# Output projection to feed-forward norm as one 30-beat pipeline, with the scan-first service order in the delta net

### What does this kernel compute?

```python
h = rms_norm(x, g_mix_pre); proj = h @ w_in
attn_o = window_attention(...)          # 8 heads, +-128 tokens, rotary, sink
dn_o   = gated_deltanet(...)            # 4 heads, both directions, gated norm
mix = concat([attn_o, dn_o]) @ w_out                    # "oproj"
x = x + rms_norm(mix, g_mix_post)
hq = rms_norm(x, g_cross_pre)                           # "norm_b"
kv = rms_norm(mem, g_mem) @ w_ckv                       # 256 memory tokens
q  = hq @ w_cq                                          # 4 heads of 256
p  = softmax(q k^T / 16); c = (p v) @ w_co              # "cross", "co"
x = x + rms_norm(c, g_cross_post)
f = swiglu(rms_norm(x, g_ffn_pre), w_gate_up, w_down)   # width 2816
x = x + rms_norm(f, g_ffn_post)
```

### What was edited?

1. The memory norm and the cross attention's keys and values become a stage "mem" between the input projection and the window attention. Their results stay in the on-chip memory through the attention and the delta net; in exchange the delta net's buffers Dx, D2 and eg go from two to one and kqg from four to three.
2. In the delta net, every engine serves the open units at step 11 or later (scan and norm) first, the oldest first, and then the others, the youngest first. The exponential of the cumulative gate and the products that use it (kqg) move from step 1 to step 5. `w_out` and `w_cq` are requested near the last unit instead of behind the stage.
3. oproj, norm_b, the cross queries, cross, co and norm_d become one stage "mid" of 30 beats. In a beat tile g is projected, tile g-1 normed and transposed, query block g-5 made, scores g-7 taken, softmax and values g-8 done, tile g-12 put through `w_co`, and g-13 transposed for the feed-forward stage. Scores now stand with queries on the partitions, so the probabilities are transposed on TensorE and the sums come from ScalarE's accumulation. The first gate/up weights and most of `w_dn` are loaded inside the stage.

```diff
         Ltab = A.alloc("Ltab", [108, 32, 128], BF16)
         Rtab = A.alloc("Rtab", [108, 512], BF16)
         A.release("g_", "g3", "gr", "gx", "gy", "gxs", "gTs", "gtot", "spx", "spa", "alb", "dtb", "ab")
-        dn_oT = A.alloc("dn_oT", [128, 4, S_LEN], BF16, top=True)
-        Dx = [A.alloc("Dx%d" % i, [128, 512], F32) for i in range(2)]
-        D2 = [A.alloc("D2%d" % i, [128, 512], F32) for i in range(2)]
-        eg = [A.alloc("eg%d" % i, [128, 512], F32) for i in range(2)]
+        Dx = A.alloc("Dx0", [128, 512], F32)
+        D2 = A.alloc("D20", [128, 512], F32)
+        eg = A.alloc("eg0", [128, 512], F32)
         qkb = [A.alloc("qkb%d" % i, [128, 4, 128], BF16) for i in range(4)]
         Mb = [A.alloc("Mb%d" % i, [128, 4, 128], BF16) for i in range(2)]
-        kqg = [A.alloc("kqg%d" % i, [128, 4, 2, 128], BF16) for i in range(4)]
+        kqg = [A.alloc("kqg%d" % i, [128, 4, 2, 128], BF16) for i in range(3)]
...
+        MB = 30
+        def on(g, off):
+            return 0 <= g - off < 16
+        TSEQ = []
+        for g in range(MB):
+            TSEQ += [(k_, g - o_) for k_, o_ in (("t3", 13), ("tp", 8), ("t2", 1)) if on(g, o_)]
+        TNO = {x: i for i, x in enumerate(TSEQ)}
         def pool_ep(pool, k, tmp, xin, xout):
...
                     ins = pe.matmul(out=pb_[:, 0:144], lhsT=hT[:, c, TS[t]], rhs=wsl[0][:, c, 0:144], start=c == 0, stop=c == 7)
                 ins.then_inc(tk_mm, 1)
             pe.wait_ge(tk_mm, NT)
+            pe.sem_inc(ph["pe"], 1)
+            begin(pe, "mem")
+            pe_norm(pe, "c", 2, norm_c_mem)
+            k = 0
...
+                    for c in range(8):
+                        ins = pe.matmul(out=bank(k % 8)[:, 0:256], lhsT=wsm[q4][:, c, nn * 128:(nn + 1) * 128], rhs=memT[:, c, :], start=c == 0, stop=c == 7)
+                    ins.then_inc(kv_mm, 1)
+                    k += 1
+            for q4 in range(2):
+                pe.wait_ge(d_wm0 if q4 == 0 else d_wm1, 32)
+                for mt in range(2):
+                    pe.wait_ge(kv_a, k - 7)
+                    for c in range(8):
...
+        def pe_mid(pe):
+            def tbank(kind, i):
+                n = TNO[(kind, i)]
+                if n:
+                    pe.wait_ge(m_te, n)
+            for g in range(MB):
+                if on(g, 12):
+                    c_ = g - 12
+                    if c_ == 0:
+                        pe.wait_ge(d_wco, 32)
+                    pe.wait_ge(m_oc, 4 * (c_ // 4) + 4)
+                    if c_:
+                        pe.wait_ge(m_s2, c_)
+                    for c in range(8):
+                        for hf in range(2):
+                            ins = pe.matmul(out=bank(2 + hf), lhsT=mixT[:, c, TS[c_]], rhs=wco[:, c, CS[hf]], start=c == 0, stop=c == 7)
+                    ins.then_inc(m_c, 1)
+                if on(g, 13):
+                    t = g - 13
+                    pe.wait_ge(m_h2, t + 1)
+                    tbank("t3", t)
+                    for c in range(8):
+                        ins = pe.transpose(out=bankb(7)[:, c, :], in_=hb2[t % 2][:, TS[c]], identity=identb)
+                    ins.then_inc(m_t3, 1)
+                if on(g, 5):
+                    u = g - 5
+                    if u == 0:
+                        pe.wait_ge(d_wcq, 16)
+                    pe.wait_ge(m_te, TNO[("t2", 4 * (u // 4) + 3)] + 1)
+                    if u:
+                        pe.wait_ge(m_qv, u)
+                    mid_q(pe, u, 0)
+                if on(g, 8):
+                    u = g - 8
+                    pe.wait_ge(m_pn, u + 1)
+                    tbank("tp", u)
+                    for mt in range(2):
+                        for i in range(4):
+                            ins = pe.transpose(out=bankb(7)[:, 4 * mt + i, :], in_=Pb[u % 2][:, i, TS[mt]], identity=identb)
+                    ins.then_inc(m_tp, 1)
+                if on(g, 5):
+                    u = g - 5
+                    pe.wait_ge(m_qa, u + 1)
+                    mid_q(pe, u, 1)
+                if on(g, 8):
+                    u = g - 8
+                    pe.wait_ge(m_te, TNO[("tp", u)] + 1)
+                    for dc in range(2):
+                        for mt in range(2):
+                            ins = pe.matmul(out=bank(4 + dc), lhsT=vc[:, mt, TS[2 * (u % 4) + dc]], rhs=PTb[u % 2][:, mt, :], start=mt == 0, stop=mt == 1)
+                    ins.then_inc(m_v, 1)
+                if on(g, 0):
+                    if g == 0:
+                        pe.wait_ge(d_wo, 48)
+                    else:
+                        pe.wait_ge(m_s1, g)
+                    for c in range(8):
+                        for hf in range(2):
+                            ins = pe.matmul(out=bank(hf), lhsT=mixT[:, c, TS[g]], rhs=wo[:, c, CS[hf]], start=c == 0, stop=c == 7)
+                    ins.then_inc(m_o, 1)
+                if on(g, 7):
+                    u = g - 7
+                    pe.wait_ge(m_qa, u + 1)
+                    pe.wait_ge(m_qv, u + 1)
+                    if u:
+                        pe.wait_ge(m_oc, u)
+                    for i in range(4):
+                        for dc in range(2):
+                            ins = pe.matmul(out=pbig[2][:, 256 * i:256 * i + 256], lhsT=qcb[u % 4][:, dc, TS[i]], rhs=kcT[:, 2 * (u % 4) + dc, :], start=dc == 0, stop=dc == 1)
+                    ins.then_inc(m_s, 1)
+                if on(g, 1):
+                    t = g - 1
+                    pe.wait_ge(m_h1, t + 1)
+                    tbank("t2", t)
+                    for c in range(8):
...
         def beats(e, work):
             for g in range(4 * NU + 16):
-                for n in reversed(range(max(0, (g - 19 + 3) // 4), min(NU - 1, g // 4) + 1)):
+                ns = range(max(0, (g - 19 + 3) // 4), min(NU - 1, g // 4) + 1)
+                for n in [n for n in ns if g - 4 * n >= 11] + [n for n in reversed(ns) if g - 4 * n < 11]:
...
-                if n:
-                    pe.wait_ge(e_ex, n)
+                if n >= 2:
+                    pe.wait_ge(e_ex, n - 1)
...
                     ins = pe.matmul(out=zpair(n)[:, 256 * h:256 * h + 256], lhsT=kqT[:, h, t, 0, :], rhs=kqT[:, h, t, :, :].rearrange("p a n -> p (a n)"), start=True, stop=True)
                 ins.then_inc(e_gm, 1)
-            elif r == 1:
-                pe.wait_ge(e_dx, n + 1)
+            elif r == 5:
+                pe.wait_ge(e_dx, min(n + 2, NU))
+                if n >= 3:
+                    pe.wait_ge(s_o, n - 2)
                 pe.matmul(out=bank(6), lhsT=Ltab[0:96, u, :], rhs=Rtab[0:96, :], start=True, stop=True).then_inc(e_ep, 1)
             elif r == 3:
...
+        def act_rms(act, src, col, s_, n):
+            act.activation(out=mjunk, in_=src, func=AF.Square, accum_out=small[:, col:col + 1]).then_inc(s_, 1)
+            act.wait_ge(s_, 3 * n + 1)
+            act.activation(out=small[:, col + 1:col + 2], in_=small[:, col:col + 1], func=AF.Ln, scale=1.0 / D, bias=EPS).then_inc(s_, 1)
+            act.wait_ge(s_, 3 * n + 2)
+            act.activation(out=small[:, col + 1:col + 2], in_=small[:, col + 1:col + 2], func=AF.Exp, scale=-0.5).then_inc(s_, 1)
...
+        def act_mid(act):
+            for g in range(MB):
+                if on(g, 1):
+                    t = g - 1
+                    act.wait_ge(m_o, t + 1)
+                    act_rms(act, pbig[0][:], 2 * (t % 4), m_a1, t)
+                if on(g, 8):
+                    u = g - 8
+                    mx, nb = small[:, 32 + 4 * (u % 2):36 + 4 * (u % 2)], small[:, 40 + 4 * (u % 2):44 + 4 * (u % 2)]
+                    act.wait_ge(m_mx, u + 1)
+                    act.mul(out=nb, in_=mx, mul=-1.0 / 16).then_inc(m_nb, 1)
+                    act.wait_ge(m_nb, u + 1)
+                    if u >= 2:
+                        act.wait_ge(m_tp, u - 1)
+                    for i in range(4):
+                        ins = act.activation(out=Pb[u % 2][:, i, :], in_=pbig[2][:, 256 * i:256 * i + 256], func=AF.Exp, scale=1.0 / 16, bias=small[:, 40 + 4 * (u % 2) + i:41 + 4 * (u % 2) + i], accum_out=small[:, 48 + 4 * (u % 2) + i:49 + 4 * (u % 2) + i])
+                    ins.then_inc(m_p, 1)
+                if on(g, 12):
+                    t = g - 12
+                    act.wait_ge(m_c, t + 1)
+                    act_rms(act, pbig[1][:], 16 + 2 * (t % 4), m_a2, t)
...
+                if on(g, 1):
+                    t = g - 1
+                    act.wait_ge(m_x1, t + 1)
+                    act_rms(act, x1[:, t, :], 8 + 2 * (t % 4), m_n1, t)
+                if on(g, 8):
+                    u = g - 8
+                    act.wait_ge(m_v, u + 1)
...
-                if n >= 2:
-                    act.wait_ge(e_qk, n - 1)
-                    act.wait_ge(e_d2, n - 1)
-                act.activation(out=Dx[n % 2], in_=bank(6), func=AF.Exp).then_inc(e_dx, 1)
-            elif r == 1:
+                if n:
+                    act.wait_ge(e_qk, n)
```

(169 more changed lines are left out.)

350 lines of the change are left out of this document (135 added, 215 removed).

### Where does the old version spend its time?

One profiled execution on the slowest core, in us unless ns is written; L12 is line 12 of the kernel. 1 busy time (PEld: TensorE's weight loads), 2 busy tenths in 40 slices (PEclk: granted clock), 3 DMA queues, 4 the chain that ended last, 5 costly groups with the idle time before them and its releaser, 6 DMA issues.

```text
span 1764.4 us, 24347 instructions; the slowest of 8 cores (1751.9 to 1764.4 us)
## 1 busy us (share of the span) xinstructions
PE 1325.5 (75%) x8195; PEld 674.7 (38%) x8195; DVE 548.6 (31%) x904; ACT 685.5 (39%) x1280; POOL 542.3 (31%) x433
## 2 busy tenths in 40 slices
PE   1248767678657659988739349887599999799997
PEld 1123331123223338876614224333344444344443
DVE  2453110001110148888714611343512111111111
ACT  3310035546655439988713611543511111111111
POOL 0013245543221238899816100035000012100012
PEclk9999785569787869999969579999599999899999
DMA  7300230000100000000044360353144411344301
GB/s 168 126 0 7 37 48 0 1 1 8 17 1 0 1 10 3 2 2 3 2 108 143 61 116 16 48 91 65 36 72 74 82 31 53 73 82 73 60 36 60
DMA packets 37812, 80.25 MB, mean 45 GB/s; under 512 B 5018, under 2 KB 20646, under 8 KB 37566
## 3 DMA queue, kind: packets, MB, share of 16 engines
q0 software_dynamic: 26928, 46.44, 16.7%
q1 hardware_dynamic: 10766, 32.27, 5.5%
HBM read 116.54 MB, written 8.59 MB: 71 GB/s over the span
## 4 chain that ended last, share of the span: by engine, by line
PE 59%; ACT 11%; DMA 9%; issue 7%; POOL 6%; DVE 6%; SPq 0%; ACTq 0%; POOLq 0%; DVEq 0%
PE pb L654 17%; PE pb L669 15%; PE pb L462 4%; PE pb L731 4%; PE pb L587 3%; PE pb L741 3%; DMA arena<-x 2%; ACT arena L360 2%; PE pb L475 2%; ACT arena L951 2%; PE pb L851 2%; DMA arena<-w_gu 2%; DVE arena L380 1%; DMA arena<-w_out 1%; POOL arena L1499 1%
## 5 line engine op out<-in xcount | busy, mean ns | idle before, releaser
L654 PE MATMUL pb<-arena 128*128 128x512 bf16 x1408 | 309.7, 383 | 23.9 <-DMA arena<-w_gu 23.7
L669 PE MATMUL pb<-arena 128*128 128x512 bf16 x1216 | 268.1, 384 | 28.2 <-DMA arena<-w_out 21.9
L654 PEld LDWEIGHTS pb<-arena 128*128 128x128 bf16 x1408 | 138.1, 99 | 195.2 <-issue 34.4
L669 PEld LDWEIGHTS pb<-arena 128*128 128x128 bf16 x1216 | 119.8, 99 | 176.2 <-issue 36.6
L424 POOL TENSOR_TENSOR arena<-arena 128x1024 f32<-128x1024 f32 x48 | 112.6, 2347 | 227.1 <-DVE arena L420 227.1
L1312 DVE TENSOR_TENSOR arena<-pb,arena 128x512 bf16<-128x512 f32 x88 | 56.8, 686 | 277.1 <-ACT arena L1038 276.9
L1038 ACT ACTIVATE arena<-pb 128x512 bf16<-128x512 f32 x88 | 47.8, 594 | 244.9 <-PE pb L654 244.8
L395 PE MATMUL pb<-arena 128*128 128x128 bf16 x400 | 50.6, 306 | 117.7 <-DVE arena L380 117.7
L410 ACT ACTIVATE arena<-pb 128x1024 f32<-128x1024 f32 x48 | 49.2, 1024 | 227.6 <-PE pb L669 227.6
L1108 ACT CAST arena<-pb 128x512 bf16<-128x512 f32 x224 | 124.4, 602 | 15.5 <-PE pb L855 12.0
L1482 POOL DMA_DIRECT2D arena<-w_gu x44 | 23.4, 532 | 313.3 <-PE pb L654 277.6
(11 more groups left out here) (197 smaller groups left out, 2125.2 us busy)
## 6 DMA issues: line engine op xcount, KB each, us to landing
arena<-w_gu POOLq DMA_DIRECT2D x44, 512.0 KB, 5.5
arena<-x SPq DMA_DIRECT2D x32, 512.0 KB, 3.6
out<-arena SPq DMA_DIRECT2D x16, 512.0 KB, 2.6
arena<-w_inr POOLq DMA_DIRECT2D x6, 1024.0 KB, 15.0
arena<-w_dn POOLq DMA_DIRECT2D x3, 1536.0 KB, 25.4
arena<-w_ckv POOLq DMA_DIRECT2D x4, 1024.0 KB, 11.8
arena<-w_cq POOLq DMA_DIRECT2D x2, 1024.0 KB, 10.2
arena<-w_co POOLq DMA_DIRECT2D x2, 1024.0 KB, 12.1
```

The costliest lines, as they stand in the source:

```text
L654: ins = pe.matmul(out=bank(B + 2 * a_ + nn), lhsT=w_[:, c, a_, :], rhs=h3T[:, c, CS[tg * 2 + nn]], start=c == 0, stop=c == 7)
L669: ins = pe.matmul(out=p2[:, CS[hf]], lhsT=lhs(c), rhs=w_[:, c, CS[hf]], start=c == 0, stop=c == nk - 1)
```

### What were the times without the change?

| | before |
|---|---|
| median of 3 runs (lowest to highest) | 1766.46 us (1765.51 to 1768.03) |
| the profiled execution: its time, its span on the slowest core | 1765.93 us, 1764.4 us |
| spans of the eight cores | 1751.9 to 1764.4 us |
| busy: PE, ACT, DVE, POOL | 1325.5, 685.5, 548.6, 542.3 us |
| mean granted TensorE clock, of full speed | 0.88 |
| DMA | 80.25 MB, mean 45 GB/s |

### What did the forecast say?

The pipeline was taken as bounded by TensorE in full beats and by the norm's square, scale, add chain in short ones. 1766 - 60 (pipeline) - 5 (weights) + 30 (memory stage) + 40 (delta net) = 1771 us, range 1735 to 1798.

### What happened to the run time?

The kernel now needs 5.4% more time.

| | before | after |
|---|---|---|
| median (lowest to highest) | 1766.91 us (1765.51 to 1768.03) | 1877.57 us (1856.24 to 1971.61) |
| the profiled execution: time, span | 1765.93, 1764.4 us | 1856.24, 1854.5 us |
| busy: PE, ACT, DVE, POOL | 1325.5, 685.5, 548.6, 542.3 us | 1360.9, 703.0, 574.8, 533.6 us |

The changed kernel is slower: the ratio is 1.0536, with a 95% interval of 1.0497 to 1.0576. Some executions of it, and of the kernels with the old order and with the norm last further down, were held at a lower clock on one or both dies, and as the ratios leave these out, its time is to be read as about 1861 us and not as the median.

What follows compares the result with a forecast made beforehand.

Steps and rivals of the forecast that it cites:

- the memory stage: Before the delta net: not hidden where it now stands, most of its 45 us, about 30 us without its query weights.
- the pipeline: Delta net's end to first gate/up matmul: 381 us becomes about 315 us with the start, taking off about 60 us.
- the earlier gate/up weights: Gate/up weights loaded earlier, inside the pipeline stage: take off some 5 us more.
- the price of the longer loop: Delta net's second half: GpSimd idles 2.5 us or more in each of some 13 units, about 40 us.
- The loop through ScalarE: Delta net's second half: ScalarE, held by the norm first, reaches the gate exponential late; GpSimd idles 2.5 us or more a unit.
- The loop through VectorE: Delta net's second half: more GpSimd idling where VectorE's step 11 and TensorE stand behind the reduction too; not sized separately.
- The three matrix steps: In the pipeline: three matrix steps of about 57 us each, part of some 235 us with transposes, scores and values.
- The other way it could have ended: Delta net: ScalarE doesn't fall behind, the delta net keeps its time, kernel about 1733 us; chance of faster 0.34.

### Why was the prediction wrong?

**The outcome and its main cause.** The kernel became 90 us longer (1764.4 to 1854.5 us on the slowest core). The delta net alone grew by 82.0 us, and the new service order in it is the cause of 73 of them: put into the old kernel by itself, it took that kernel from about 1768.7 to 1845.2 us (one execution), and with the old order put back the changed kernel took about 1794 us and its delta net 263.5 instead of 336.6 us. The direction was forecast (slower, at 0.54), the time (1771 us, at most 1798) was not.

**Where the 85 us between forecast and measurement lie.** The forecast added 30 us for the memory stage and 40 for the delta net and took off 65 for the pipeline and the earlier gate/up weights. Measured were 38.0, 82.0 and 29.5 us. The three misses are 8, 42 and 35.5 us, all to the same side. Two sums of the forecast were also off by themselves: a pipeline of 315 us instead of 381 takes off 66 us and not 60, and 1771 less 40 is 1731 and not 1733; neither matters here.

**The step that failed: the price of the longer loop.** The prediction said that ScalarE, held by the norm served first, would reach late the gate exponential that GpSimd's double product needs, and that GpSimd would idle 2.5 us or more in each of some 13 units, about 40 us. Such a loop exists, but it was not the longest one. Each unit is timed here by GpSimd's first product in it (D2), from start to start:

- The loop through ScalarE was sized about right. With the norm last on VectorE only, its chain of waits ran through ScalarE's line, and one unit of the second half took 10.41 us against 8.25 before: 2.2 us more.
- The loop through VectorE was longer. It was named as "more" and had at most some 7 of the 40 us. On VectorE the next unit's step 11 (a subtraction that the scan's next product needs) stood behind the reduction of GpSimd's square, so the scan's product, the products behind it on TensorE and ScalarE's copies all started after it. It is worth another 2.7 us a unit (13.10 against 10.41). The two don't add: the longer loop sets the time, and with the norm last on ScalarE alone a unit still took 13.04 us. Counting one engine's line of instructions where four engines use the same order gave about half of the 4.85 us a unit.
- The stretches outside those units were taken as unchanged. From the first D2 to that of unit 19, before the first square of a norm, it took 134.5 us against 123.8; in the middle of it a unit took 7.25 us instead of 6.56, with a wait of TensorE for step 11 of 0.5 us in each. The tail behind the last D2 took 46.0 against 29.6 us, and 36.6 us with the old order put back, so 7.0 of these 16.4 us aren't the order's. The twelve units between took 54.9 us more. 10.7 + 54.9 + 16.4 = 82.0 us.

**The pipeline gives back less than forecast.** It was forecast at about 315 us with 14 to 15 us for a full beat and 8 for a short one; it took 350.1 against 379.6 before, so 29.5 us came off instead of 60 and more. The full beats took 15.0 us and the last short ones 8.7, nearly as said. The forecast had no time for beats between these two kinds, so the 35 us can't be split exactly; part of them lies there. The beats that have queries, scores and softmax but not all the matrix steps weren't short: the output projection's starts stand at 1114.65, 1132.01, 1149.15 us, 17 us apart, longer than the full ones. There the chain runs through the softmax of one block, and TensorE waits. The chain of waits after, start us, us, what:

```profile
1104.18 1.22 DVE arena L1330
...
1105.49 0.21 ACT arena L1038
...
1106.61 1.12 ACT arena L1043 x5
...
1107.82 0.19 DVE arena L1341
...
1108.10 1.64 DVE arena L1344 x4
...
1109.99 0.61 PE pb L665 x8
1110.59 2.55 PE pb L709 x8
1113.15 1.71 PE pb L676 x4
```

Maximum (L1330), negation (L1038), four exponentials (L1043), reciprocal and scaling (L1341, L1344): 5.8 us on two engines, from 1104.18 to 1109.99, before TensorE may transpose the probabilities (L665) and go on in its own fixed order. It waited 38.5 us in all at those transposes, 19.4 us of it for the scaling and 19.0 us for VectorE's copy of other transposes out of the same bank (L1320). The forecast had no term for this chain.

The three matrix steps also took longer than the 57 us each that the forecast took over from the stages before, where the output projection was busy for 57.05 us at a granted clock of 0.96. In the pipeline their products are (busy us, mean ns of one | idle us before):

```profile
L685 PE MATMUL pb<-arena 128*128 128x512 bf16 x256 | 68.5, 429 | 15.5 <-DVE arena L1315 14.3 <-ACTq L1119 1.2
L709 PE MATMUL pb<-arena 128*128 128x512 bf16 x256 | 66.5, 406 | 4.5 <-ACT arena L1054 2.5 <-DVE arena L1320 2.0
L642 PE MATMUL pb<-arena 128*128 128x512 bf16 x256 | 64.7, 411 | 8.6 <-DVE arena L1315 7.2 <-ACT arena L1064 1.4
```

That is 199.7 us instead of 172 (57.05, 57.92 and 57.10 in the stages before), in a stretch whose windows outside the full beats show granted clocks from 0.68 to 1.00, most of them below 0.95. How much of these 28 us lengthened the stretch isn't shown.

**The memory stage.** It was forecast at 30 us, not hidden where it now stands. The delta net started 38.0 us later, so this was right in kind and 8 us low. The chain of waits after shows one load that nothing hides: the second half of the key and value weights is requested when the first has been used.

```profile
250.85 8.98 PE pb L506 x64
...
260.36 13.16 DMA arena<-w_ckv
```

The products of the keys before that load took 9.0 us, and the load 13.2 us.

**The other way it could have ended** was that ScalarE wouldn't fall behind and the kernel would take 1733 us. With the old order put back the changed kernel took about 1794 us, still 1.5% slower than before. So even without the loop the change doesn't pay: the pipeline's 21 us there (379.6 to 358.4) don't cover 40 us ahead of the delta net, nearly all of it the memory stage, 9 us in it and 3 us in the feed-forward stage.

**Why one late operation holds the next.** In the second half of the kernel after, the product that step 11 of the next unit needs had ended at 893.96 us and VectorE was idle from 894.60 us, yet it stood still until the reduction could start on GpSimd's square at 897.43, and took step 11 0.6 us later; over the 16 norms it waited 49.6 us for the square. The Trainium skill says in PSUM — Partial Sum Buffer, section Engine vs sequencer instructions, that the queues of ScalarE, VectorE and GpSimd are strict FIFO. The trace agrees.

### What carries over to other kernels?

Where engines with fixed instruction orders work on several units at once, write down for each engine what stands between two dependent steps, follow the circle through all of them, and compare its length with the busiest engine's time: here 8.25 us of GpSimd against a circle of 13.1 us. In this kernel an operation that waits for the busiest engine belongs last in its beat on every engine, VectorE's reduction as well as ScalarE's Ln and Exp (8.89 us a unit with the norm last, 13.10 with it first); "oldest first" put it first. And price a pipeline beat also by the longest chain inside it, in the beats that are not full as well.

### What did the runs show of the hardware?

With the long loop TensorE's clock was lower. In the second half the granted clock of the windows was 0.74 to 0.87 of full speed, where the kernel before had 1.00, though TensorE was busy 28 of 40 us. The share of busy time doesn't tell the two apart: from 850 to 885 us TensorE stood still for 8.0 us in all in the kernel after and for 9.8 us in the kernel before. The length of the single waits does, in these runs: it stood still for 3.9 us at once, waiting for VectorE's step 11, in the kernel after (clock 0.78), and never for more than 1.6 us in the kernel before (clock 1.00); with the norm last on VectorE alone it was at most 1.5 us (1.00), on ScalarE alone 2.5 us (0.76). Between two of these waits both levels are seen. At the lower one the pieces of the chain are twice as long: four products of 128 columns in the ladder take 0.43 us in the kernel after, at 900.59 us, and at full clock 0.22 us, as in this chain of the kernel with the scan first and the norm last, whose clock stayed at 1.00:

```profile
874.33 0.22 PE pb L872 x4
874.55 0.24 PE pb L876 x4
```

So a part of the 2.7 us a unit that came back when VectorE was freed is clock: the windows of 850 to 885 us show 1.00 there and 0.78 in the kernel after. In the chain after, the pieces of TensorE at the lower level fill 3.4 us, from 899.79 to 903.17; in the chain of the old kernel with the new order the pieces fill 4.9 us. Half of that, 1.7 to 2.4 us a unit, is an estimate of the clock's share. By it the circle through VectorE would be about 11 us at full clock, still longer than 10.41. No run separates it. The Trainium skill, TensorE: Matmul & The Clock Gate, section What's actually happening, tells of the same two levels, 1.2 and 2.4 GHz; 0.43 against 0.22 us for the same four products agrees.

A small load lands late behind a large one. In the chain of waits after, the last of three gain vectors, 512 KB as a broadcast, held the first beat for 7.9 us; with the old order put back it was 15.8 us, about the 8 us by which that pipeline stretch is longer (358.4 against 350.1 us). What differs is the 2 MB load of `w_cq`, requested near the delta net's last unit: in the kernel after it had landed when the gain vector was requested (25.8 us after 987.39), with the old order it was still on its way (34.1 us after 919.99). Alone, in the kernel before, the same vector took 3.5 us. VectorE waits for all three vectors ahead of its first beat, though the last one is first used in beat 12. The first row is of the kernel after:

```profile
1014.06 7.88 DMA arena<-g_ffn_pre
```

and this one of the kernel with the old order put back:

```profile
943.45 15.77 DMA arena<-g_ffn_pre
```
